# Turns over row groups and column halves in the mixer's small products, and another order in its tail

## The chip, the cores and the metric

The kernel runs on one core of one Trainium2 chip. The metric is the device time of an execution in microseconds (us), as the median of several runs on the same chip; a change is told as the ratio of two such times. The trace comes from one profiled execution of the same program.

## The reference: what is computed

One inference step of a two-layer hybrid decoder (model width 1024). 256 prompt tokens and 8 x 4 = 32 sample tokens go through the layers together, 288 columns in all. Each layer projects the normed input into three groups of heads, joins their outputs in one output projection, and adds a feed-forward part. In outline:

```python
def layer(x):
    z = rmsnorm(x) @ w_in
    zdn, zrw, zrt = split(z)
    o_dn = delta_group(zdn)       # gated DeltaNet, 6 heads x 64, chunks of 64 tokens
    o_rw = rwkv_group(zrw)        # RWKV-7, 6 heads x 64
    o_rt = retention_group(zrt)   # RetNet retention, 4 heads, keys 32, values 64
    x = x + concat(o_dn, o_rw, o_rt) @ w_out
    return x + (swiglu if layer 0 else moe_top2_of_8)(rmsnorm(x))

# inside rwkv_group: two low-rank products on 64 columns each
w = -softplus(-(w0 + tanh(wl) @ w2)) - 0.5
a = sigmoid(a0 + al @ a2)
# state update per token:  S <- S diag(w) + (S a) b^T + v k^T
# then per head: y = (y - mean) * rsqrt(mean((y - mean)^2) + eps) * ln_g + ln_b, the bonus, the gate

# inside retention_group, for each chunk of tokens
inner = ((q @ k^T) * dmask) @ v          # within the sequence
cross = (q * decay) @ state              # what the earlier state adds
state = state * decay + k^T @ v
# then the same norm per head, times rt_ln * silu(gate)
```

The sample tokens are eight sequences of four tokens, each with a state of its own; the prompt starts from a zero state. The new states are outputs too.

## The kernel before, in words

There is one program for each engine, written out by hand in order; semaphores join them (`wait(engine, signal, layer, number)` waits for a signal, `.then_inc` gives one). So the order of the work around the change is the order of the calls in each engine's program. No scheduler moves anything.

**Tiles.** Most activations stand feature by token: 128 partitions of features, 288 columns of tokens (`NT`). `TILES` splits the 288 tokens into 128, 128 and 32. `half(h)` is partitions 0 to 63 or 64 to 127, where a pair of 64-wide heads has its even and its odd head. A sample sequence has 4 columns (`DS`), and there are 8 of them (`NB`). `RW_K` (3, 4, 5) are the feature tiles of the RWKV outputs, `RT_KS` (6, 7) those of the retention outputs, and 0, 1, 2 those of DeltaNet, all in one tensor `OT`.

**TensorE (PE).** Every product is issued by the helper `mm` (lines 543 and 544), so nearly all of PE's work in the trace has line L544, and products are told apart by their tiles and shapes. A product reads its weights (`lhsT`) from some partitions and writes to some partitions of a PSUM bank: `w2a2[64:128, ...]` uses only the rows 64 to 127 of the array, `b[s, ...]` with `s` a half uses only 64 of its columns. The trace gives the tile as rows*columns: "64*128" is 64 rows and 128 columns. `fill` (L516) takes the next of 8 PSUM banks in a ring, and waits until its earlier reader has freed it. `tr` (line 558 in the profile) is a transpose.

The functions of PE that the change or the steps of the prediction touch:
- `lora` (L698): the two low-rank products. The y products (tokens by 384, one for each of the three token tiles) read partitions 0 to 63; the a products (128 features by 288 tokens, three) read partitions 64 to 127.
- `dn_prepare` (L726): small products over the two column halves in turn, three token tiles. It isn't changed.
- `rt_weights` (L996): scores of the retention heads, each head in its own group of 32 rows. It isn't changed.
- `rt_outputs` (L1022): retention's inner part for the prompt tokens and the sample tokens, four products for each of four heads; two heads share a bank.
- `rt_crossed` (L1037): retention's cross part of the sample tokens, 8 sequences x 4 heads, products of 32 rows by 64 columns with only 4 tokens.
- `sample_state` (L978): new states of the sample sequences, of DeltaNet (y = 0) and of RWKV (y = 1), for one pair of heads p; with y = 1 it has four products of 512 columns.
- `means` (L1063) and `variances` (L1068): sums over a head's features through a constant matrix; `variances` waits for VectorE's squares (`osq_ok`).
- `out_products` (L1074): products of the output projection for token tile t, block of output columns c (`WOUT_LOADS`: 320, 384, 320 columns) and a list of feature tiles. `out_projection` (L1087) orders them. `go_ahead` does those whose inputs are ready early, DeltaNet's, then retention's (behind `rtn_ok`); behind `rec_ok` come RWKV's, then whole blocks with the other calls of `sample_state` between.

**VectorE (DVE)** runs, at the end of the mixer (L2246 to L2254), `deviations(l, RT_KS)`, `rt_state`, `sample_chunks(l, 1)`, `rw_deviations`, `rt_normed`, `rw_normed`, `residual`. The deviations subtract the mean and give the squares. `rt_normed` (L1840) scales retention's outputs by the roots that ScalarE makes (`scaled`, with its operation on L1828), multiplies by the gate and gives `rtn_ok`. `rw_normed` does so for RWKV and gives `rec_ok`. `residual` (L1857) first decays the old sample states and adds the bank of `sample_state(l, 1, 0)`, then adds the first block of output columns.

**ScalarE (ACT)** makes the roots of retention, then those of RWKV (`head_roots`, L2477, called in L2603 and L2604).

**GpSimd (POOL)** writes the block-diagonal right sides for `sample_state` (the "spreads", L2736 to L2752). For the third pair it waits until PE has filled the bank of `sample_state` of the first pair (L2739, L2740), since it reuses that one's place. Behind the spreads it issues the store of the prompt's RWKV state (p_rw).

**SyncE (SP)** issues the loads of the weights; its program isn't changed.

Of the kernel before, what the change touches and what calls it, by code (L numbers as in the profile page):

```python
# [32 lines left out]
P = 128  # L33
# [150 lines left out]
def trunk(nc, x_in, consts, route_consts, pcol, rw_w2a2, rw_g2, rw_w0, ln_final, router, w_in, w_out, ffn, moe,  # L184
          conv_state, shift_state, dn_state, rw_state, rt_state,
          y_out, conv_out, shift_out, p_dn, p_rw, p_rt, s_dn, s_rw, s_rt):
    with ExitStack() as ctx:
# [459 lines left out]
        def _(pe):  # L647
# [50 lines left out]
            def lora(l):  # L698
                if l == 0:
                    pe.wait_ge(inputs, 32)  # L700
                wait(pe, lora_loaded, l, 2)
                wait(pe, lora_ok, l, 0)
                for t, (t0, n) in enumerate(TILES):
                    b, full = fill(pe, l, "y", t)
                    mm(pe, b[0:n, 0:384], zs[0:64, 9, t0:t0 + n], w2a2[0:64, :]).then_inc(full, 1)
                for f in range(3):
                    b, full = fill(pe, l, "a", f)
                    mm(pe, b[:, 0:NT], w2a2[64:128, f * P:(f + 1) * P], zs[64:128, 9, :]).then_inc(full, 1)

# [268 lines left out]
            def sample_state(l, y, p):  # L978
                wait(pe, UX_ok, l, y * 3 + p)
                b, full = fill(pe, l, y, "SS", p)  # L980
                for q in range(2):
                    h = 2 * p + q
                    s = half(h)[0]
                    flat = lambda k: spread_at(y, p, k).rearrange("p a b -> p (a b)")
                    if y:
                        mm(pe, b[s, :], nat[2][0:32, 3, h, :], flat(2 + q), stop=False)
                    i = mm(pe, b[s, :], nat[2][0:32, 1, h, :], flat(q), start=not y)
                i.then_inc(full, 1)
# [33 lines left out]
            def rt_outputs(l):  # L1022
# [3 lines left out]
                for p in range(2):  # L1026
                    b, full = fill(pe, l, "rto", p)
                    for hh in range(2):
                        h, s = 2 * p + hh, slice(64 * hh, 64 * hh + 64)
                        m = rt_products[:, h * 384:(h + 1) * 384]  # L1030
                        mm(pe, b[s, 0:P], rt_value(0, h), m[:, 0:P])
                        mm(pe, b[s, P:SEQ], rt_value(0, h), m[:, P:SEQ], stop=False)
                        mm(pe, b[s, P:SEQ], rt_value(1, h), m[:, SEQ:SEQ + P], start=False)
                        i = mm(pe, b[s, SEQ:NT], rt_value(2, h)[0:32, :], rs[0:32, 32 * h:32 * h + 32])
                    i.then_inc(full, 1)

            def rt_crossed(l):  # L1037
                wait(pe, rt_state_in, l, 0)
                for p in range(2):
                    b, full = fill(pe, l, "rtc", p)  # L1040
                    for hh in range(2):
                        h, s = 2 * p + hh, slice(64 * hh, 64 * hh + 64)
                        k4 = slice(32 * h, 32 * h + 32)
                        for x in range(NB):
                            i = mm(pe, b[s, DS * x:DS * (x + 1)], SSr[k4, x, :], rt_qd[k4, DS * x:DS * (x + 1)])
                    i.then_inc(full, 1)

# [39 lines left out]
            def out_projection(l):  # L1087
# [10 lines left out]
                go_ahead(1, 0, first)  # L1098
                sample_state(l, 1, 0)
                go_ahead(2, 0, first)  # L1100
                variances(l, 2, RW_K)
                wait(pe, rtn_ok, l, 0)
                go_ahead(0, 1, first + list(RT_KS))
                for t in range(3):
                    out_products(l, t, 0, ahead[t, 0][0], RT_KS)
                wait(pe, rec_ok, l, 0)
                for t in range(3):
# [302 lines left out]
        def _(dve):  # L1410
# [783 lines left out]
            for l in range(DEPTH):  # L2194
# [54 lines left out]
                rt_state(l)  # L2249
                sample_chunks(l, 1)  # L2250
                rw_deviations(l)
                rt_normed(l)
                rw_normed(l)
# [669 lines left out]
```

## Time and profile before

| what | value |
|---|---|
| median of the runs of before | 1882.81 us |
| the runs | 1881.41, 1882.81, 1885.12 us |
| span of the profiled execution | 1868.0 us |
| the span against the median | 14.8 us less; the execution's own device time isn't listed apart |
| PE busy, of the span | 1831.5 us, 98% |
| VectorE (DVE) busy | 467.7 us, 25% |
| ScalarE (ACT) busy | 249.1 us, 13% |
| GpSimd (POOL) busy | 90.3 us, 5% |
| the chain that ended last, by engine | PE 93%, DVE 4%, ACT 1% |

The span is the time between the first and the last instruction that the profiler recorded. All rows below belong to that one execution. "PE" in a row is a matmul, "PEld" a load of weights, which overlaps with matmuls. A row of the timeline puts neighbouring instructions of the same kind together: its start, the time from the start of the first to the end of the last, and how many they are (x6); the shape named is that of the first, others may be among them. "[0.29 <-DVE hT L1425]" behind a row says that the engine was idle for 0.29 us before it, and that VectorE's instruction of line 1425 on tile hT released it. In the windows, PEclk is the clock that TensorE was granted, as a share of full speed.

### The profile page before, as it was taken

The numbers are of one execution on the slowest core, as the hardware profiler recorded it, in microseconds if no ns is written. First come the engines' busy times: TensorE is split into PE (matmuls) and PEld (weight loads), VectorE is DVE, ScalarE is ACT, GpSimd is POOL, SyncE is SP. The second block draws the span as 40 slices with busy tenths as digits, with TensorE's granted clock in tenths as the row PEclk, the third lists the DMA queues.
The fourth block names the chain that finished last, engine by engine and source line by source line (L and its number), as shares of the span: only waits on it lengthen the run. The fifth ranks groups of instructions, "written<-read, shape, count | busy, mean of one in ns | idle before, by whom it ended". The sixth has DMA issues, their size and how long they took to land.

```text
span 1868.0 us, 38916 instructions
## 1 busy us (share of the span) xinstructions
PE 1831.5 (98%) x17940; PEld 1008.3 (54%) x17940; DVE 467.7 (25%) x1039; ACT 249.1 (13%) x570; POOL 90.3 (5%) x118
## 2 busy tenths in 40 slices
PE   7999999999999999999999999999999999999997
PEld 6778876666666777887573333333333333333332
DVE  2436644300000343664541001001000100110031
ACT  2342222100000244222210000000000000000001
POOL 0000012100000000001310000000000000000000
PEclk9999987999999999999889999999999999999999
DMA  7330022733320433001299999999999999999992
GB/s 245 102 105 3 4 66 65 302 123 134 136 114 1 131 102 105 3 3 67 65 369 376 405 402 415 403 422 415 405 419 399 420 402 423 419 404 415 414 414 96
DMA packets 66665, 453.65 MB, mean 243 GB/s; under 512 B 10208, under 2 KB 37152, under 8 KB 42048
## 3 DMA queue, kind: packets, MB, share of 16 engines
q1 hardware_dynamic: 60704, 431.43, 57.7%
q0 software_dynamic: 5376, 19.49, 2.8%
q8 instruction: 144, 2.36, 0.5%
q10 hardware_dynamic: 416, 0.16, 0.0%
q14 instruction: 25, 0.20, 0.0%
HBM read 441.47 MB, written 9.60 MB: 241 GB/s over the span
## 4 chain that ended last, share of the span: by engine, by line
PE 93%; DVE 4%; ACT 1%; issue 1%; DMA 0%; DVEq 0%; SPq 0%
PE bank L544 92%; PE bank L558 2%; DVE ring L1425 1%; DVE work L1425 1%; DVE hT L1425 1%; DMA X<-x_in_dram 0%; DVE X L1425 0%; DVE work L1428 0%; DVE AV L1760 0%; ACT ring L2367 0%; DVE hT L1828 0%; DVE hT L1852 0%; ACT work L2391 0%; ACT L2280 0%; ACT L2370 0%
## 5 line engine op out<-in xcount | busy, mean ns | idle before, releaser
L544 PE MATMUL bank<-ring,hT 128*32 128x512 f32 (+2 forms) x6336 | 624.4, 537 | 0.0
L544 PEld LDWEIGHTS bank<-ring,hT 128*32 128x32 f32 (+1 forms) x6336 | 224.8, 112 | 397.3 <-issue 385.0
L544 PE MATMUL bank<-hT,ring 128*128 128x288 f32 x1632 | 404.2, 407 | 1.7 <-DVEq L1478 1.5
L544 PE MATMUL bank<-ring,work 128*32 128x512 f32 (+4 forms) x3168 | 390.8, 569 | 0.0
L544 PEld LDWEIGHTS bank<-hT,ring 128*128 128x128 f32 x1632 | 308.4, 190 | 98.1 <-issue 13.8
L1425 DVE TENSOR_TENSOR work<-work,bank 128x384 f32<-128x384 f32 (+2 forms) x142 | 77.9, 560 | 763.9 <-ACT work L2512 501.0
L544 PEld LDWEIGHTS bank<-ring,work 128*32 128x32 f32 (+3 forms) x3168 | 129.6, 116 | 238.3 <-issue 235.1
L2512 ACT ACTIVATE work<-bank 128x512 f32<-128x512 f32 (+1 forms) x48 | 26.1, 544 | 548.2 <-PE bank L544 548.2
L544 PE MATMUL bank<-ring 64*64 64x64 f32 (+11 forms) x1152 | 77.0, 278 | 3.1 <-DVE SS L1425 2.7
L2276 ACT ACTIVATE ring<-bank 128x32 f32<-128x32 f32 (+7 forms) x144 | 41.2, 336 | 194.0 <-PE bank L544 168.6
L544 PEld LDWEIGHTS bank<-ring 64*64 64x64 f32 (+6 forms) x1152 | 53.8, 141 | 17.3 <-issue 13.0
L2120 DVE COPY hT<-bank 128x512 f32<-128x512 f32 x8 | 5.5, 692 | 226.4 <-PE bank L544 226.4
L544 PEld LDWEIGHTS bank<-work 64*64 64x64 f32 x1728 | 53.8, 138 | 6.2 <-issue 5.5
L544 PE MATMUL bank<-work 64*64 64x64 f32 x1728 | 56.4, 222 | 0.0
L2276 ACT ACTIVATE hT<-bank 128x192 f32<-128x192 f32 (+1 forms) x24 | 10.1, 420 | 325.2 <-PE bank L544 325.1
L562 POOL TENSOR_TENSOR ring<-ring,C 32x512 f32<-32x512 f32 x36 | 36.5, 1035 | 321.6 <-DVE ring L1425 266.2
L1425 DVE TENSOR_TENSOR ring<-ring 128x384 f32<-128x384 f32 (+5 forms) x40 | 27.0, 688 | 94.8 <-ACT ring L2276 79.1
L544 PE MATMUL bank<-C 128*128 128x128 f32 (+2 forms) x350 | 43.9, 273 | 0.0
L544 PE MATMUL bank<-work,ring 64*64 64x64 f32 (+1 forms) x1120 | 43.3, 226 | 0.4
L2488 ACT ACTIVATE work<-bank 128x288 f32<-128x288 f32 x22 | 9.0, 411 | 238.3 <-PE bank L544 238.3
L2776 POOL DMA_DIRECT2D y_rows<-hT x7 | 3.9, 554 | 752.1 <-DVE hT L2128 752.1
L544 PEld LDWEIGHTS bank<-C 128*128 128x128 f32 (+2 forms) x350 | 38.1, 183 | 2.9 <-issue 0.8
(257 smaller groups left out, 1072.2 us busy)
## 6 DMA issues: line engine op xcount, KB each, us to landing
ring<-moe_dram SPq DMA_DIRECT2D x168, 2048.0 KB, 11.6
ring<-ffn_dram SPq DMA_DIRECT2D x22, 1536.0 KB, 12.9
ring<-w_in_dram SPq DMA_DIRECT2D x18, 1536.0 KB, 6.5
ring<-w_out_dram SPq DMA_DIRECT2D x2, 1536.0 KB, 7.2
work<-w_out_dram SPq DMA_DIRECT2D x2, 1280.0 KB, 7.0
ring<-w_out_dram SPq DMA_DIRECT2D x2, 1280.0 KB, 10.3
ring<-w_in_dram SPq DMA_DIRECT2D x2, 1152.0 KB, 5.2
C<-consts_dram SPq DMA_DIRECT2D x1, 1912.5 KB, 15.9
```

What stands on the lines that cost most here:

```text
L544: return nc.tensor.matmul(out, lhsT, rhs, start=start, stop=stop, skip_group_check=True)
L558: return nc.tensor.transpose(out, in_, ident[0:n, 0:n])
L562: return eng.tensor_tensor(out, over(src, NB, 1), over(cst("bmask", rows=32), HD, 2), MUL)
L1425: return V.tensor_tensor(out, a, b, op)
L2120: V.tensor_copy(y_exp[:, 512:], banks[Y_BANKS[1]][:, :]).then_inc(y_ready, 1)
L2276: return A(out, in_, ACT.Copy)
L2488: A(silu_h[:, 0:n], banks[6][:, 0:n], ACT.Silu).then_inc(silu_done, 1)
L2512: A(hid_e[:, g, 0:n], banks[g][:, 0:n], ACT.Silu).then_inc(up_silu, 1)
L2776: pool.dma_start(to[at:at + CAP, 0:512], y_exp[0:CAP, 0:512]).then_inc(y_saved, 16)
```

## The change

It changes the order of some products on PE, and of two steps on VectorE. What is computed stays the same, and so does the number of products.
- `lora`: each a product is issued behind a y product, in place of three y products and then three a products.
- `rt_outputs`: the two heads of a bank take turns, product by product, in place of one head's four products and then the other's.
- `rt_crossed`: both banks are taken first; for each sample sequence the four heads follow each other, in place of eight sequences of one head at a time.
- `sample_state`: the two halves take turns (first both of the second kind of product, where there is one, then both of the first).
- `out_projection`: the variances of RWKV come directly behind the second go-ahead; the go-ahead of the second block of columns comes behind retention's columns of the first block; `sample_state(l, 1, 0)`, which was ahead of the third go-ahead, comes last before the wait for `rec_ok`.
- VectorE: `rt_normed` comes ahead of `rw_deviations`.

```diff
--- before.py
+++ after.py
@@ -703,9 +703,8 @@
                 for t, (t0, n) in enumerate(TILES):
                     b, full = fill(pe, l, "y", t)
                     mm(pe, b[0:n, 0:384], zs[0:64, 9, t0:t0 + n], w2a2[0:64, :]).then_inc(full, 1)
-                for f in range(3):
-                    b, full = fill(pe, l, "a", f)
-                    mm(pe, b[:, 0:NT], w2a2[64:128, f * P:(f + 1) * P], zs[64:128, 9, :]).then_inc(full, 1)
+                    b, full = fill(pe, l, "a", t)
+                    mm(pe, b[:, 0:NT], w2a2[64:128, t * P:(t + 1) * P], zs[64:128, 9, :]).then_inc(full, 1)
 
             def dn_sums(l):
 
@@ -978,13 +977,11 @@
             def sample_state(l, y, p):
                 wait(pe, UX_ok, l, y * 3 + p)
                 b, full = fill(pe, l, y, "SS", p)
+                flat = lambda k: spread_at(y, p, k).rearrange("p a b -> p (a b)")
+                for q in range(2 if y else 0):
+                    mm(pe, b[half(q)[0], :], nat[2][0:32, 3, 2 * p + q, :], flat(2 + q), stop=False)
                 for q in range(2):
-                    h = 2 * p + q
-                    s = half(h)[0]
-                    flat = lambda k: spread_at(y, p, k).rearrange("p a b -> p (a b)")
-                    if y:
-                        mm(pe, b[s, :], nat[2][0:32, 3, h, :], flat(2 + q), stop=False)
-                    i = mm(pe, b[s, :], nat[2][0:32, 1, h, :], flat(q), start=not y)
+                    i = mm(pe, b[half(q)[0], :], nat[2][0:32, 1, 2 * p + q, :], flat(q), start=not y)
                 i.then_inc(full, 1)
 
             def rt_rotated(l):
@@ -1025,25 +1022,28 @@
                 rs = keys.rearrange("p a b c -> p (a b c)")
                 for p in range(2):
                     b, full = fill(pe, l, "rto", p)
-                    for hh in range(2):
-                        h, s = 2 * p + hh, slice(64 * hh, 64 * hh + 64)
-                        m = rt_products[:, h * 384:(h + 1) * 384]
-                        mm(pe, b[s, 0:P], rt_value(0, h), m[:, 0:P])
-                        mm(pe, b[s, P:SEQ], rt_value(0, h), m[:, P:SEQ], stop=False)
-                        mm(pe, b[s, P:SEQ], rt_value(1, h), m[:, SEQ:SEQ + P], start=False)
+                    pair = [(2 * p + hh, slice(64 * hh, 64 * hh + 64)) for hh in range(2)]
+                    weights = lambda h, a: rt_products[:, h * 384 + a:h * 384 + a + P]
+                    for h, s in pair:
+                        mm(pe, b[s, 0:P], rt_value(0, h), weights(h, 0))
+                    for h, s in pair:
+                        mm(pe, b[s, P:SEQ], rt_value(0, h), weights(h, P), stop=False)
+                    for h, s in pair:
+                        mm(pe, b[s, P:SEQ], rt_value(1, h), weights(h, SEQ), start=False)
+                    for h, s in pair:
                         i = mm(pe, b[s, SEQ:NT], rt_value(2, h)[0:32, :], rs[0:32, 32 * h:32 * h + 32])
                     i.then_inc(full, 1)
 
             def rt_crossed(l):
                 wait(pe, rt_state_in, l, 0)
-                for p in range(2):
-                    b, full = fill(pe, l, "rtc", p)
-                    for hh in range(2):
-                        h, s = 2 * p + hh, slice(64 * hh, 64 * hh + 64)
-                        k4 = slice(32 * h, 32 * h + 32)
-                        for x in range(NB):
-                            i = mm(pe, b[s, DS * x:DS * (x + 1)], SSr[k4, x, :], rt_qd[k4, DS * x:DS * (x + 1)])
-                    i.then_inc(full, 1)
+                pair = [fill(pe, l, "rtc", p) for p in range(2)]
+                for x in range(NB):
+                    for h in range(RT_H):
+                        b, full = pair[h // 2]
+                        s, k4 = half(h)[0], slice(32 * h, 32 * h + 32)
+                        i = mm(pe, b[s, DS * x:DS * (x + 1)], SSr[k4, x, :], rt_qd[k4, DS * x:DS * (x + 1)])
+                        if x == NB - 1 and h % 2:
+                            i.then_inc(full, 1)
 
             def rt_prompt_state(l):
                 b, full = fill(pe, l, "rts")
@@ -1096,13 +1096,13 @@
                 wait(pe, dnn_ok, l, 0)
                 go_ahead(0, 0, first)
                 go_ahead(1, 0, first)
-                sample_state(l, 1, 0)
+                variances(l, 2, RW_K)
                 go_ahead(2, 0, first)
-                variances(l, 2, RW_K)
                 wait(pe, rtn_ok, l, 0)
-                go_ahead(0, 1, first + list(RT_KS))
                 for t in range(3):
                     out_products(l, t, 0, ahead[t, 0][0], RT_KS)
+                go_ahead(0, 1, first + list(RT_KS))
+                sample_state(l, 1, 0)
                 wait(pe, rec_ok, l, 0)
                 for t in range(3):
                     out_products(l, t, 0, ahead[t, 0][0], RW_K).then_inc(ahead[t, 0][1], 1)
@@ -2248,8 +2248,8 @@
                 deviations(l, RT_KS)
                 rt_state(l)
                 sample_chunks(l, 1)
+                rt_normed(l)
                 rw_deviations(l)
-                rt_normed(l)
                 rw_normed(l)
                 residual(l)
                 norm_outputs(l)
```

## Rows read from the trace of the kernel before

**Rows 1.** Chain of waits, in order of time: start us, us, engine, tile, line.

```profile
13.52 136.08 PE bank L544 x618
...
266.44 12.38 PE bank L544 x177
...
317.29 17.20 PE bank L544 x88
```

**Rows 2.** Timeline, `lora` of layer 0, PE and weight loads: start us, us, what.

```profile
72.25 2.31 PE L544 MATMUL bank<-w2a,work 64*128 64x384 f32 x6
...
73.73 0.13 PEld L544 LDWEIGHTS bank<-w2a,work 64*32 64x32 f32 x2 [0.55 <-issue]
...
74.49 1.72 PE L544 MATMUL bank<-work,w2a 64*128 64x288 f32 x6
...
76.14 0.51 PE L544 MATMUL bank<-hT,ring 128*128 128x288 f32 x1
```

**Rows 3.** Timeline of PE, the first records of `rt_weights`, layer 0.

```profile
252.30 0.93 PE L544 MATMUL bank<-ring 32*128 32x256 f32 x8
```

**Rows 4.** Timeline of PE, the first head of `rt_outputs`, layer 0.

```profile
268.64 1.89 PE L544 MATMUL bank<-ring 128*64 128x128 f32 x8
```

**Rows 5.** Timeline of weight loads: `dn_prepare` (two rows), `rt_outputs` (second and third head).

```profile
137.99 2.60 PEld L544 LDWEIGHTS bank<-C,ring 128*64 128x64 f32 x48 [0.39 <-issue]
...
140.76 0.78 PEld L544 LDWEIGHTS bank<-C,ring 32*64 32x64 f32 x24 [0.17 <-issue]
...
271.38 0.85 PEld L544 LDWEIGHTS bank<-ring 32*64 32x64 f32 x8 [0.17 <-issue]
...
272.40 0.85 PEld L544 LDWEIGHTS bank<-ring 32*64 32x64 f32 x8 [0.17 <-issue]
```

**Rows 6.** Windows: us, busy (x) of PE, PEld, DVE, ACT, POOL, PEclk, DMA, GB/s.

```profile
268.65:270.45 1.80, 1.80 (x9) 1.42 (x8) 0.64 (x3) 0.00 (x0) 0.00 (x0) 0.50 0.04 9
277.60:304.80 27.20, 25.75 (x251) 19.68 (x247) 10.21 (x25) 6.62 (x10) 7.92 (x8) 0.50 0.20 60
304.90:317.20 12.30, 12.10 (x49) 6.21 (x47) 5.93 (x11) 5.15 (x8) 5.70 (x6) 1.00 0.33 111
```

**Rows 7.** Timeline of PE, `rt_crossed`, layer 0.

```profile
273.52 3.19 PE L544 MATMUL bank<-ring,SSr 32*64 32x4 f32 x63
```

**Rows 8.** Timeline of PE, means, go-aheads, `sample_state`, variances, RWKV columns, `sample_state`.

```profile
298.88 3.22 PE L544 MATMUL bank<-hT,C 128*128 128x288 f32 x6 [0.55 <-DVE hT L1425]
301.89 4.88 PE L544 MATMUL bank<-work,hT 128*128 128x320 f32 x12
306.69 1.94 PE L544 MATMUL bank<-ring 32*64 32x512 f32 x8
...
309.23 1.72 PE L544 MATMUL bank<-ring,C 128*128 128x288 f32 x6
...
317.29 4.17 PE L544 MATMUL bank<-work,hT 128*128 128x320 f32 x18 [0.29 <-DVE hT L1425]
...
328.04 1.94 PE L544 MATMUL bank<-ring 32*64 32x512 f32 x8
```

**Rows 9.** Timeline of VectorE behind the retention products.

```profile
277.64 0.66 DVE L1657 SCALAR_TENSOR_TENSOR S<-S,decay,bank 128x64 f32<-128x64 f32 x3 [8.35 <-PE bank L544]
```

**Rows 10.** Timeline of VectorE: a deviation, the squares, `rt_normed`.

```profile
300.31 0.46 DVE L1425 TENSOR_TENSOR hT<-hT,bank 128x288 f32<-128x288 f32 x1 [1.69 <-PE bank L544]
...
302.69 1.17 DVE L1425 TENSOR_TENSOR ring<-hT 128x864 f32<-128x864 f32 x1
303.79 2.51 DVE L1828 SCALAR_TENSOR_TENSOR hT<-hT,PC,ring 128x288 f32<-128x288 f32 x2
306.33 0.76 DVE L1425 TENSOR_TENSOR hT<-hT,ring 128x576 f32<-128x576 f32 x1
```

**Rows 11.** Timeline of GpSimd's spreads around the tail.

```profile
300.92 5.06 POOL L562 TENSOR_TENSOR work<-ring,C 32x512 f32<-32x512 f32 x4
308.74 4.03 POOL L562 TENSOR_TENSOR ring<-ring,C 32x512 f32<-32x512 f32 x4 [2.76 <-PE bank L544]
```

## The prediction

> **What bounds the kernel now.** I read the chain of waits first: almost all of it is TensorE (PE), and nearly always one line, the helper through which every product is issued. Three of its pieces contain edited code: 136.08 us of unbroken PE work in the input projection, 12.38 around the retention products, 17.20 in the output projection [rows 1]. In such a piece a PE saving shortens the run, unless another wait ends there soon behind. So I ask of each edit, from the timeline: does PE already run these products side by side, and what is late next? The windows give the clock, VectorE's and GpSimd's timelines who waits.
>
> Every float32 product is two matmuls in the records; a "record" is one of them. Half clock is 1.2 GHz, full is 2.4.
>
> **Lora (lines 698 to 708).** Now the y group takes 72.25 to 74.49 (2.24 us) and the a group 74.49 to 76.14 (1.65 us): 3.89 in file [rows 2]. After the edit an a product follows each y product; y reads partitions 0 to 63, a reads 64 to 127, and their banks differ. That PE runs two row groups side by side over the same columns is in the trace: `rt_weights` issues heads in turn, each in its own 32-row group, and eight of its records, two heads, are over in 0.93 us [rows 3]. Four of them have 256 columns and four 128; in file, at the 0.109 per 128 columns of the next part, they would be 1.3 us before the last one drains. The third y product has another tile (64 by 32), and the loads show an idle 0.55 us at that change of shape [rows 2], so I let it run alone. Left is y's 2.24, the third a product, 1.65 / 3 = 0.55, and 0.13 for another change of shape: 2.92, so 0.97 us less a layer. Ends: 0 (nothing abreast) and 1.65 (all of a hidden). I take 0.97, by the row of two abreast. The piece of 136.08 us has no wait in it, so it passes on.
>
> **`rt_outputs`.** Four heads in file, each with three products of a 128 by 64 tile, then one of a 32 by 64 tile. The eight records of the first take 1.89 us [rows 4]. The 32-row loads of the second and third come at 271.38 and 272.40: 1.02 us a head at full clock [rows 5]. The first one ran at half clock (0.50, [rows 6]). The same 128 by 64 shape with alternating column halves stands in `dn_prepare`: 48 loads in 2.60 us, 0.054 each, so a round of two abreast takes 0.109 [rows 5], and a head's six in file would be 0.65 of its 1.02. So a pair in turns costs what one head costs now. Today the halves can't overlap, since the first head's 32-row product stands between them. New: 1.9 for the pair at half clock and 1.0 for the other, 2.9 in place of 4.9 (268.64 to 273.52, where the next group starts [rows 7]). Ends: 0 and that 2.0.
>
> **`rt_crossed`.** 63 of its 64 records (32 products) take 3.19 us [rows 7]; one head's eight products follow each other, and the next head starts near its end. After the edit the heads take turns, each in its own 32-row group, two per bank. The same 32 by 64 tile makes twelve rounds of two abreast in 0.78 us [rows 5], 0.06 a round with the edges off. Four abreast: 16 rounds, 0.96, and 0.1 at the ends: 1.05 us. Two abreast: 32 rounds, 1.95. In file: 64 by 0.058, 3.7, which is 0.5 worse than now. I take 1.05, because different row groups run abreast [rows 3] and no row limits that to two; the other ends are kept below.
>
> Together 8.0 us become 3.9: 4.1 less a layer. **What is late next:** VectorE idled 8.35 us for PE alone before it could go on at 277.64 [rows 9]; its own inputs to PE were done before. Behind it the same chain of PE, ScalarE, VectorE, PE runs, only earlier.
>
> **`sample_state`.** Its eight records take 1.94 us [rows 8]; 512 columns are four times 0.109, so that is four rounds of 0.43 and the drain: the halves overlap today. The new order is worth 0.
>
> The Trainium skill, page "TensorE: Matmul & The Clock Gate", section Part 3, says MATMULs run in "strict FIFO, no reordering". By it these eight records, in their order of today, would need seven rounds, 3.0 us and the drain; the trace has 1.94, and the measurement decides. By the same sentence `rt_crossed` would come to two abreast, and the sum to 8.5.
>
> **The tail (`out_projection`).** The same products in another order: PE's total stays. Removed: PE's idle 0.29 us before the RWKV columns [rows 8]. Added: one more change of tile shape, 0.17 us by the loads [rows 5]. Net gain 0.1 a layer.
>
> `rt_normed` goes ahead of `rw_deviations` on VectorE. It takes 2.51 + 0.76 us, part of it while GpSimd spreads [rows 10, 11]. VectorE is free at 298.9 at the latest, when its last addition releases the means [rows 8]. Started then (its roots are ready), it ends at 302.2; the deviations (three by some 0.46, as the one at 300.31) at 303.6, the squares (1.17) at 304.8. PE comes to the variance products when two go-aheads end, 306.7 (301.89 + 4.88 [rows 8]): 1.9 us to spare. Of the go-aheads 1.9 us fall behind 304.8, where the clock is full [rows 6]; at full clock the other 2.9 would be 1.5 less, and 0.4 is left. The means' 3.2 ahead of them would give 1.6 more. From the variances to `rec_ok` it is 8.0 us (309.23 to 317.29, where PE's wait for it ends [rows 8]), so `rec_ok` moves to 314.7. The products now between 306.69 and 317.0 (10.3 us) still come ahead of that wait, so PE reaches it last, and is the bound. Ends: +0.29, and -1.2 where both are at full clock and PE waits for the squares.
>
> Moved with `sample_state(1,0)`: its four products, and GpSimd's last four spreads, which wait for its bank. They slide from 308.74 to about 317, take 4.03 us, and their readers run at 328.04 [rows 8, 11]: 7 us to spare. The store of p_rw behind them slides too; nothing in the layer waits for it. VectorE's addition of that bank finds it late, but VectorE is 2.5 us ahead by then. No load on SP's queue is moved past.
>
> **Sum.** 2 x (0.97 + 4.1 + 0.1) = 10.3 us. The profiled execution spans 1868.0; launch and end lie outside it, and the median of the runs is 14.8 above. Taken from the median: 1882.8 - 10.3 = 1872.5. What a measurement can tell from no change is 0.2%, 3.8 us, about the spread of the runs of before (1881.41 to 1885.12).
>
> **Rivals.** (a) *Fewer abreast.* `rt_crossed` comes to two abreast: 0.9 less a layer, 1874.3. In file 2.65 less, 1877.8; and with lora not abreast either, 1879.7. For it: no row shows four 32-row groups at once, and heads 0 and 1 write one bank. Against: they do so today, and 64 records took less than 64 by 0.058.
>
> The Trainium skill, page "TensorEngine Tiling (Array Packing)", Gotcha 1, says different row tiles cannot use one PSUM bank at the same time. That speaks against this turn order. By it the time is (a)'s, 1874.3 to 1877.8.
>
> (b) *The time comes back at the variances.* PE waits 1.2 us a layer there, because VectorE does `rt_normed` first, under GpSimd, and the 0.1 is lost: 2 x 1.3 more, 1875.1. For it: only 0.4 to spare at full clock, from where it decides. Against: 1.9 as the clock is.
>
> (c) *Slower: the clock stays down.* It was half from 277.6 to 304.8 and full for the 12.3 us of columns behind [rows 6]; I take layer 1 to be alike. With the retention products over sooner, the sparse stretch begins sooner. If the clock came back only behind those columns, they would cost up to 25 us more in two layers: 1898. It decides from 10.3 us of columns at half clock, 5.2 a layer. Against: the means and go-aheads, at which it comes back now, stay.
>
> (d) *The clock falls well.* Means and go-aheads spent 6 us at half clock (298.88 to 304.8 [rows 6, 8]); at full they would take half, 3 less. An estimate of half as much for layer 1 makes it 1868.0.
>
> **How the numbers follow.** Forecast 0.68 (own range 1869.5 to 1875.5, by what the clock does), (a) 0.13, (b) 0.10, (c) 0.03, (d) 0.06. 1867.5 to 1878.0 takes in (a), (b) and (d); out are (c), lora in file, and noise. Faster: the forecast, (a), (b), (d), less some noise and lora in file: 0.92; same 0.05; slower 0.03.
>
> **What would show it.** Lora's twelve records end 2.9 us after their start. `rt_outputs` takes 2.8 to 3.1 us, `rt_crossed` 1.0 to 1.1, and VectorE's idle behind them falls to about 4. No wait at `rec_ok`; variances 2.5 us earlier; GpSimd's last spreads behind the second block. I am wrong if `rt_crossed` still takes 1.9 or more, if PE waits anew at the variances, or if the half-clock stretches grow by some 10 us.

## The result and the profile after

The changed kernel took 1859.81 us in the median of seven runs (1851.89 to 1863.25); beside them the kernel before took 1881.09 (1866.95 to 1885.12). The ratio is 0.9897, with a 95% interval of 0.9866 to 0.9929. So it is about 1% faster. Faster was the forecast, but the gain is about twice the forecast one (1872.5 / 1882.8 = 0.9945), and the median lies below the range.

One thing is needed to read these times: **the mean granted clock of PE differs from run to run of one and the same kernel.** In the runs of the kernel before, beside the experiments on five chips, it lay between 0.966 and 0.981 and the time between 1862.7 and 1885.5 us. They are 118; two that agree in time and clock count once, so 117 below. A mean clock c means that 2 x (1 - c) of the time was at half clock. A straight line through the 117 runs is

time = 1835.2 us + 0.393 x (us at half clock),

and the runs scatter about it with a standard deviation of 1.5 us. Where I say "at equal clock" below, I mean a kernel's distance from this line; the rest of its difference to the mean of before (1873.7 us, clock 0.9738) is "by clock". So "by clock" is read off a line. Kernels with a mean clock above 0.981 lie beyond its runs; among the runs of the other kernels, with clocks up to 0.986, the slope is 0.38, which moves no kernel by more than some 0.5 us.

The seven runs of before beside the changed kernel have a mean of 1879.2 us, 5.5 above that of the 117. Whether the chip or chance made them longer isn't shown. The gain in the means is 20.9 us against those seven, and 15.4 against the 117.

The retention products of layer 0 in the changed kernel's profile (span 1855.1 us); timeline of PE: start us, us, what.

```profile
266.82 3.06 PE L544 MATMUL bank<-ring 128*64 128x128 f32 x30
269.65 0.23 PE L544 MATMUL bank<-ring,SSr 32*64 32x4 f32 x3
269.71 0.22 PE L544 MATMUL bank<-ring 32*64 32x32 f32 x2
269.73 1.11 PE L544 MATMUL bank<-ring,SSr 32*64 32x4 f32 x61
270.77 0.34 PE L544 MATMUL bank<-ring 64*64 64x64 f32 x4
```

`rt_outputs` runs from 266.82 to 269.65, 2.83 us in place of 4.9 [rows 4, 7]; `rt_crossed` from 269.65 to 270.77, 1.12 us in place of 3.19 [rows 7]. Both are as forecast (2.9 and 1.05). For `rt_outputs` that is in part luck: the forecast had one pair at half and one at full clock, and here the clock was 0.53 from 266.8 to 269.2, nearly all of it at half. In layer 1 it was 0.50 throughout, and the two took 3.3 and 2.0 us. Lora, in the same view:

```profile
73.60 0.59 PE L544 MATMUL bank<-w2a,work 64*128 64x384 f32 x1
73.61 0.75 PE L544 MATMUL bank<-work,w2a 64*128 64x288 f32 x2
...
74.67 1.24 PE L544 MATMUL bank<-w2a,work 64*128 64x384 f32 x3
75.84 0.75 PE L544 MATMUL bank<-work,w2a 64*128 64x288 f32 x2
76.52 0.75 PE L544 MATMUL bank<-hT,ring 128*128 128x288 f32 x2
```

A y and an a product start 0.01 us apart, and the next work starts at 76.52: 2.92 us in place of 3.89 [rows 2], the forecast figure. VectorE's timeline behind the retention products:

```profile
271.77 0.66 DVE L1657 SCALAR_TENSOR_TENSOR S<-S,decay,bank 128x64 f32<-128x64 f32 x3 [4.24 <-PE bank L544]
```

Its idle time fell from 8.35 [rows 9] to 4.24, still for PE: nothing else came in between. Now the tail, PE and VectorE, layer 0 (the last PE row: layer 1):

```profile
287.37 1.70 PE L544 MATMUL bank<-hT,C 128*128 128x288 f32 x6 [0.55 <-DVE hT L1425]
288.90 3.39 PE L544 MATMUL bank<-work,hT 128*128 128x320 f32 x12
293.68 1.72 PE L544 MATMUL bank<-ring,C 128*128 128x288 f32 x6 [1.39 <-DVE ring L1425]
...
302.44 1.93 PE L544 MATMUL bank<-ring 32*64 32x512 f32 x8
304.30 4.17 PE L544 MATMUL bank<-work,hT 128*128 128x320 f32 x18
...
895.76 1.72 PE L544 MATMUL bank<-ring,C 128*128 128x288 f32 x6 [1.69 <-DVE ring L1425]
```

```profile
287.16 2.14 DVE L1828 SCALAR_TENSOR_TENSOR hT<-hT,PC,ring 128x288 f32<-128x288 f32 x2
289.33 1.48 DVE L1425 TENSOR_TENSOR hT<-hT,ring 128x576 f32<-128x576 f32 x1
290.73 1.42 DVE L1425 TENSOR_TENSOR hT<-hT,bank 128x288 f32<-128x288 f32 x3
292.18 1.44 DVE L1425 TENSOR_TENSOR ring<-hT 128x864 f32<-128x864 f32 x1
```

GpSimd's spreads in the same stretch:

```profile
285.72 4.46 POOL L562 TENSOR_TENSOR ring<-ring,C 32x512 f32<-32x512 f32 x4 [25.44 <-DVE ring L1425]
290.29 5.23 POOL L562 TENSOR_TENSOR work<-ring,C 32x512 f32<-32x512 f32 x4
```

The wait at `rec_ok` [rows 8] is gone, but PE now waits 1.39 and 1.69 us at the variances, for the squares. That is rival (b), in both layers. `sample_state`'s eight records take 1.93 us, 1.94 before [rows 8]: its new order is worth nothing, as forecast. The chain of waits shows the same (start us, us, what); where 12.38 us of PE stood around the retention products [rows 1] there are 7.76, and in the tail the chain now leads over VectorE's `rt_normed`, deviations and squares to the variances, and from there to the end of the output projection without a wait:

```profile
264.68 7.76 PE bank L544 x175
...
287.17 2.13 DVE hT L1828 x2
...
292.18 1.45 DVE ring L1425
293.68 27.80 PE bank L544 x130
```

Last, the windows that were half clock before [rows 6], cut where the clock changes now (columns as there):

```profile
271.00:279.00 8.00, 7.02 (x199) 6.32 (x195) 4.67 (x17) 0.94 (x4) 0.00 (x0) 1.00 0.02 5
279.00:286.50 7.50, 7.50 (x66) 4.70 (x65) 1.81 (x3) 4.21 (x6) 0.78 (x1) 0.54 0.00 0
286.50:293.00 6.50, 5.24 (x29) 3.54 (x25) 5.96 (x8) 1.74 (x3) 6.40 (x7) 1.00 0.76 237
...
859.60:886.90 27.30, 26.40 (x364) 21.48 (x362) 8.30 (x23) 4.04 (x9) 0.00 (x0) 0.50 0.01 2
```

In layer 0 the 27 us at half clock have shrunk to about 7; in layer 1 the profiled execution still has 27. Only runs can tell whether that is the kernel or chance.

### The profile page after: what moved, and what is told of

Same layout as the page of the kernel before. It is cut to its first block, busy times and chain, and to the rows that moved or that the text cites. A ratio compares the mean times of both kernels' runs of the same rounds, so it can differ in the third digit from the quotient of the medians.

```text
span 1855.1 us, 38918 instructions
## 1 busy us (share of the span) xinstructions
PE 1817.0 (98%) x17940; PEld 995.0 (54%) x17940; DVE 469.1 (25%) x1039; ACT 249.0 (13%) x570; POOL 91.5 (5%) x118
## 4 chain that ended last, share of the span: by engine, by line
PE 94%; DVE 5%; ACT 1%; issue 1%; DMA 0%; DVEq 0%
PE bank L544 92%; PE bank L558 2%; DVE ring L1425 1%; DVE work L1425 1%; DVE hT L1425 1%; DVE work L1428 0%; DVE X L1425 0%; DVE hT L1828 0%; DMA X<-x_in_dram 0%; DVE AV L1760 0%; ACT work L2391 0%; ACT L2280 0%; DVE work L2169 0%; ACT work L2539 0%; ACT stat L2280 0%
## 5 line engine op out<-in xcount | busy, mean ns | idle before, releaser
L544 PEld LDWEIGHTS bank<-hT,ring 128*128 128x128 f32 x1632 | 310.0, 191 | 97.5 <-issue 13.8
L544 PE MATMUL bank<-ring 64*64 64x64 f32 (+11 forms) x1152 | 72.1, 278 | 3.3 <-DVE SS L1425 2.7
L544 PEld LDWEIGHTS bank<-ring 64*64 64x64 f32 (+6 forms) x1152 | 49.3, 140 | 16.6 <-issue 12.3
```

What stands on the lines that cost most here:

```text
L544: return nc.tensor.matmul(out, lhsT, rhs, start=start, stop=stop, skip_group_check=True)
```

## The experiments

The theories. *Work:* each edit saves its own PE time, 10.3 us in all, and the rest is chance. *Clock:* an edit also changes how long PE is at half clock, and this gives the rest. All results, against the 117 runs of before (us; ± is a standard error, and that of a mean clock is 0.0003 to 0.0016; the ratio is the one on record against the runs of before on the same chip. It is not the quotient of the means, and differs from it by up to 0.0025):

| kernel | runs | mean us | clock | at equal clock | by clock | ratio (95%) |
|---|---|---|---|---|---|---|
| before | 117 | 1873.7 | 0.9738 | 0 | 0 | |
| the change | 7 | 1858.3 | 0.9789 | -7.8 ± 0.7 | -7.7 | 0.9897 (0.9866 to 0.9929) |
| the change (b_all) | 7 | 1857.2 | 0.9789 | -8.9 ± 0.7 | -7.7 | 0.9937 (0.9912 to 0.9962) |
| the change (g_all) | 6 | 1855.1 | 0.9810 | -7.8 ± 0.9 | -10.8 | 0.9885 (0.9843 to 0.9927) |
| a_lora | 12 | 1867.2 | 0.9768 | -2.1 ± 0.4 | -4.4 | 0.9956 (0.9937 to 0.9976) |
| f_lora_again | 12 | 1865.1 | 0.9778 | -2.6 ± 0.2 | -6.1 | 0.9958 (0.9936 to 0.9980) |
| f_lora_padded | 12 | 1873.5 | 0.9736 | -0.6 ± 0.4 | +0.4 | 1.0009 (0.9982 to 1.0035) |
| a_outputs | 12 | 1871.6 | 0.9729 | -3.5 ± 0.4 | +1.3 | 0.9989 (0.9964 to 1.0014) |
| a_crossed | 6 | 1857.6 | 0.9823 | -3.4 ± 0.9 | -12.8 | 0.9909 (0.9876 to 0.9943) |
| c_two | 12 | 1866.2 | 0.9777 | -1.7 ± 0.3 | -5.9 | 0.9965 (0.9937 to 0.9993) |
| d_thrice | 12 | 1874.1 | 0.9747 | +1.6 ± 0.4 | -1.2 | 1.0003 (0.9976 to 1.0030) |
| f_crossed_padded | 12 | 1862.0 | 0.9816 | -0.2 ± 0.4 | -11.6 | 0.9937 (0.9907 to 0.9967) |
| f_crossed_first | 6 | 1855.3 | 0.9818 | -6.4 ± 0.6 | -12.1 | 0.9907 (0.9874 to 0.9941) |
| a_tail | 12 | 1871.7 | 0.9750 | -0.3 ± 0.5 | -1.8 | 0.9981 (0.9957 to 1.0005) |
| e_all_but_crossed | 12 | 1863.6 | 0.9782 | -3.5 ± 0.4 | -6.6 | 0.9956 (0.9934 to 0.9979) |
| d_shift | 12 | 1876.4 | 0.9751 | +4.5 ± 0.5 | -1.8 | 1.0021 (0.9998 to 1.0044) |
| b_no_tail | 6 | 1852.8 | 0.9812 | -9.8 ± 0.3 | -11.1 | 0.9908 (0.9873 to 0.9943) |
| b_all_but_dve | 8 | 1852.7 | 0.9809 | -10.3 ± 0.6 | -10.7 | 0.9901 (0.9867 to 0.9935) |
| d_beats | 6 | 1850.7 | 0.9830 | -9.2 ± 0.4 | -13.8 | 0.9886 (0.9851 to 0.9921) |
| g_beats | 6 | 1852.2 | 0.9822 | -9.0 ± 1.2 | -12.6 | 0.9856 (0.9812 to 0.9900) |

### The parts alone

**Lora**, with the first part of the change's diff and nothing else:

```diff
-                for f in range(3):
-                    b, full = fill(pe, l, "a", f)
-                    mm(pe, b[:, 0:NT], w2a2[64:128, f * P:(f + 1) * P], zs[64:128, 9, :]).then_inc(full, 1)
+                    b, full = fill(pe, l, "a", t)
+                    mm(pe, b[:, 0:NT], w2a2[64:128, t * P:(t + 1) * P], zs[64:128, 9, :]).then_inc(full, 1)
```

> Only lora takes turns, all else as before. By the theory that each part saves its own PE time (work theory), lora's records end 0.97 us sooner in each layer, its twelve records taking 2.9 us in place of 3.9, and the median falls by 1.9 us (0.1%). By the rival, that the change's surplus of some 9 us over the sum is the clock and comes with an edit (clock theory), lora is far from the half-clock stretches, so the same 1.9. Over 5 us would speak against both.

2.1 us less at equal clock: the work is as forecast. But the clock rose too, by 4.4 us' worth, which neither theory expected of this edit: the mean is 6.5 us less, past the 5 that would speak against both.

**`rt_outputs`**, with that function of the change's diff alone:

```diff
-                    for hh in range(2):
...
+                    for h, s in pair:
+                        mm(pe, b[s, 0:P], rt_value(0, h), weights(h, 0))
...
```

> Only rt_outputs takes turns. Work theory: 2.0 us less a layer, 2.9 in place of 4.9 from its first record to the first of rt_crossed, 4.0 us in all, with the mean granted clock as in the kernel before. Clock theory, where this edit carries it: some 8 to 14 us less, and a mean granted clock higher by 0.003 to 0.005.

3.5 us less at equal clock (4.0 forecast), and no better clock (0.9729), so that the time itself hardly changed: 1871.6 against 1873.7.

**`rt_crossed`**, with that function alone:

```diff
-                for p in range(2):
...
+                for x in range(NB):
+                    for h in range(RT_H):
...
```

> Only rt_crossed takes turns over four row groups. Work theory: 2.1 us less a layer (1.1 in place of 3.2), 4.2 us in all, with the mean granted clock as before. Clock theory, where this edit carries it: some 8 to 14 us less, and a mean granted clock higher by 0.003 to 0.005.

At equal clock it gives 3.4 ± 0.9 (4.2 forecast). The clock is 0.9823, and of the 16 us less, 12.8 come by clock. Alone it gives as much as the whole change. Its windows over the stretches that were half clock before:

```profile
277.40:291.10 13.70, 13.70 (x189) 9.74 (x184) 4.72 (x13) 4.35 (x7) 0.58 (x1) 0.63 0.01 2
881.60:891.80 10.20, 9.65 (x45) 6.87 (x45) 4.34 (x8) 4.41 (x7) 7.87 (x8) 0.50 0.51 157
```

A clock of 0.63 over 13.70 us is some 10 us at half clock, where layer 0 before had 27; in layer 1 it is 10 in place of 24, as the kernel before shows:

```profile
881.70:905.60 23.90, 22.45 (x240) 17.43 (x237) 7.54 (x22) 6.62 (x10) 4.94 (x5) 0.50 0.09 21
```

**The tail**, on PE and VectorE:

```diff
-                sample_state(l, 1, 0)
+                variances(l, 2, RW_K)
                 go_ahead(2, 0, first)
-                variances(l, 2, RW_K)
...
+                rt_normed(l)
                 rw_deviations(l)
-                rt_normed(l)
```

> Only the order of the tail, on PE and on VectorE. As predicted: 0.1 us less a layer, so no difference. By the wait of 1.4 to 1.7 us that PE shows at the variances in the changed kernel's profile: 1.2 to 1.5 us more a layer where the clock is full there, 2.4 to 3 in all, and nothing where the means run at half clock. Clock theory, where the tail carries it: 5 to 10 us less by a clock that comes back before the means, at about 285 to 290 us in layer 0 in place of 304.9.

No difference, as predicted. In layer 0 of its profile the means ran at half clock, PE came late, and did not wait; in layer 1 they ran at full clock, and PE waited 1.58 us (layer 0 first, then layer 1):

```profile
304.35 3.22 PE L544 MATMUL bank<-hT,C 128*128 128x288 f32 x6 [0.55 <-DVE hT L1425]
307.36 3.47 PE L544 MATMUL bank<-work,hT 128*128 128x320 f32 x12
310.67 1.62 PE L544 MATMUL bank<-ring,C 128*128 128x288 f32 x6
...
906.41 1.69 PE L544 MATMUL bank<-hT,C 128*128 128x288 f32 x6 [0.56 <-DVE hT L1425]
...
912.92 1.72 PE L544 MATMUL bank<-ring,C 128*128 128x288 f32 x6 [1.58 <-DVE ring L1425]
```

So the wait hangs on the clock of the means, within one and the same execution.

### The whole, and the tail undone

**The change again**, no edit:

> The changed kernel itself, on the chip and in the minutes of its parts. The parts alone, set against the kernel before at the same mean granted clock, gave 2.2 us (lora), 3.7 (outputs), 3.2 (crossed) and 0.4 (tail): 9.5 us less if they add up, less the wait at the variances where the clock is full: 7 to 9.5 us less at equal clock. Clock theory: a mean granted clock of 0.978 to 0.982 against 0.974 before, which gives another 6 to 12 us; so a median some 14 to 19 us below that of before. If the surplus was chance: 8 to 10 us below, with a clock as before.

8.9 less at equal clock and 7.7 by clock, with a mean clock of 0.9789: as the clock theory has it. The better clock isn't chance.

**Without VectorE's new order:**

```diff
-                rt_normed(l)
                 rw_deviations(l)
+                rt_normed(l)
```

> The changed kernel with VectorE's old order (deviations of RWKV ahead of rt_normed). By the wait that the changed kernel shows at the variances (1.39 us in layer 0, 1.69 in layer 1, at full clock): it is gone, rt_normed is still ready when PE comes to the retention columns, so 2.5 to 3.1 us less than the changed kernel at equal clock. By the rival, that the wait comes back at the retention columns (rtn_ok) or at the RWKV columns (rec_ok): 0 to 1 us less.

The wait at the variances is gone, and part of it comes back at the retention columns, as the timeline of PE shows:

```profile
292.44 1.70 PE L544 MATMUL bank<-hT,C 128*128 128x288 f32 x6 [0.55 <-DVE hT L1425]
293.97 3.39 PE L544 MATMUL bank<-work,hT 128*128 128x320 f32 x12
297.20 1.62 PE L544 MATMUL bank<-ring,C 128*128 128x288 f32 x6
298.75 0.74 PE L544 MATMUL bank<-work,hT 128*32 128x320 f32 x6
300.04 3.08 PE L544 MATMUL bank<-work,hT 128*128 128x320 f32 x12 [0.54 <-DVE hT L1425]
...
308.33 1.08 PE L544 MATMUL bank<-work,hT 128*128 128x320 f32 x3
```

From the means to the RWKV columns it is 15.89 us (292.44 to 308.33); in the changed kernel 16.93 (287.37 to 304.30). So 1.0 us less a layer; at equal clock the runs give 1.4 to 2.5 less in all, with a standard error of 0.9. Between the two expectations.

**Without the tail:** lora, both retention functions and `sample_state` of the change; the diff of `out_projection` and VectorE's order left out.

> Lora, both retention parts and sample_state changed; the tail as before on both engines. At full clock the old tail waits for rec_ok (1.02 us in the run with crossed alone), the new one for the variances (1.39 and 1.69 us): so 0.5 to 1.5 us less than the changed kernel at equal clock, if the tail's new order costs more than it gives. As predicted (the tail gives 0.1 a layer): 0.2 more. Mean granted clock as with the whole change, if the retention part carries the clock.

At equal clock 0.9 to 2.0 us less than the change, with a standard error of 0.8. The pieces point the same way. The old tail's piece at full clock is in the run with `rt_crossed` alone: means at 292.23, RWKV columns at 308.41, 16.18 us, against 16.93. So the tail's new order costs more than it gives once the clock is full there.

```profile
292.23 1.70 PE L544 MATMUL bank<-hT,C 128*128 128x288 f32 x6 [0.55 <-DVE hT L1425]
...
308.41 4.17 PE L544 MATMUL bank<-work,hT 128*128 128x320 f32 x18 [1.02 <-DVE hT L1425]
```

**Without `rt_crossed`:** all of the change but that function.

> The whole change without the turns in rt_crossed. At equal clock: 2.6 (lora) and 4.0 (outputs) less, the tail between 0.8 less and 1 more: 5 to 7 us less than before. If it is rt_crossed that brings the clock (it alone came to a mean of 0.982): the mean granted clock is 0.973 to 0.977, as with the other parts alone (0.977, 0.973, 0.975), and the median falls by 4 to 10 us. If the clock comes with any shortening of the retention part: 0.979 or more, and 13 us or more.

A miss on both sides: clock 0.978, 10 us less. So `rt_crossed` isn't the only part that moves the clock; and without it the rest gives only 3.5 at equal clock, where 5 to 7 were expected. The parts' gains by clock don't add up either: 12.8 us by `rt_crossed` alone and 6.6 by the rest without it, but 7.7 to 10.8 by the whole.

### What moves the clock

**Two abreast:**

```diff
-                    for hh in range(2):
-                        h, s = 2 * p + hh, slice(64 * hh, 64 * hh + 64)
-                        k4 = slice(32 * h, 32 * h + 32)
-                        for x in range(NB):
+                    for x in range(NB):
+                        for hh in range(2):
+                            h, s = 2 * p + hh, slice(64 * hh, 64 * hh + 64)
+                            k4 = slice(32 * h, 32 * h + 32)
```

> Only rt_crossed changed, and there only two heads of a bank take turns: two abreast. Its 64 records take 1.9 to 2.1 us (before 3.2, four abreast 1.1), 1.1 us less a layer, 2.2 in all at equal clock. Clock: if the clock comes back sooner because this sparse work is shorter, the mean granted clock lies between the 0.974 of before and the 0.982 of four abreast; if it is a matter of where the later stages fall in time, it can be as with four abreast or as before.

**Four abreast, three times over:**

```diff
-                for x in range(NB):
+                for again, x in [(again, x) for again in range(3) for x in range(NB)]:
...
-                        if x == NB - 1 and h % 2:
+                        if again == 2 and x == NB - 1 and h % 2:
```

> Only rt_crossed changed, in turns over the four heads, and all its products issued three times over; its records take some 3.3 us, as long as in file. At equal clock as before (0.2 us a layer more or less). If the clock came back sooner because this sparse work is shorter, or because what follows comes earlier: mean granted clock 0.974 as before, no gain. If it is that four row groups at work at once keep the clock up: 0.980 or more, and 8 to 12 us less than before.

**One product a head:**

```diff
-                        for x in range(NB):
-                            i = mm(pe, b[s, DS * x:DS * (x + 1)], SSr[k4, x, :], rt_qd[k4, DS * x:DS * (x + 1)])
+                        for x in range(1):
+                            i = mm(pe, b[s, 0:DS * NB], SSr[k4, x, :], rt_qd[k4, 0:DS * NB])
```

> As before, but rt_crossed has one product a head in place of eight: the first sequence's state for all 32 sample tokens, so the states of the other seven sequences are left out. It takes some 0.5 us in place of 3.2: 2.7 less a layer, 5.4 at equal clock. If a shorter sparse stretch brings the clock: 0.982 or more, as with four abreast (1.1 us). If it is the four row groups: 0.974 to 0.976.

The products of `rt_crossed` in the timeline of PE, layer 0, four abreast, then two, then three times over, then one product a head, one fence for each kernel:

```profile
273.23 1.03 PE L544 MATMUL bank<-ring,SSr 32*64 32x4 f32 x60
```

```profile
273.58 1.75 PE L544 MATMUL bank<-ring,SSr 32*64 32x4 f32 x62
```

```profile
273.02 3.23 PE L544 MATMUL bank<-ring,SSr 32*64 32x4 f32 x188
```

```profile
273.26 0.26 PE L544 MATMUL bank<-ring,SSr 32*64 32x32 f32 x4
...
273.34 0.24 PE L544 MATMUL bank<-ring,SSr 32*64 32x32 f32 x4
```

So in a row by length: some 0.3 us (one product a head), clock 0.982; 1.1 us, 0.982; 1.8 us, 0.978; 3.2 us in file (before), 0.974; 3.2 us in turns, 0.975. In these kernels the clock goes with the length of this piece, not with the number of row groups at work: three times over, four row groups are at work for 3.2 us, and the clock is that of before. The standard errors of these clocks are some 0.001. Where the piece is shorter, the work behind it also comes sooner; the next run keeps that work in its place. (`c_two` gave 1.7 of the 2.2 us expected at equal clock, `f_crossed_first` 6.4 of 5.4. `d_thrice` costs 1.6 us at equal clock, where 0.2 a layer was expected; in layer 1 of its profile PE stands idle for 1.00 us among these products, at 882.0, with no wait shown.)

**Dense products behind it.** Does the short piece itself count, or only that the work behind it comes sooner?

```diff
                     rt_crossed(l)
+                    beats(pe, 8)
```

> Turns in rt_crossed alone, with eight dense 128x128 products right behind it, about the 2.1 us that it saves, so that what follows comes when it came before. At equal clock as before, within 0.5 us. If the clock comes from the sparse work being short: mean granted clock 0.980 to 0.984, 11 to 14 us less at most by clock. If it comes from the later stages being earlier: 0.974.

The eight products fill just the time saved:

```profile
272.99 1.03 PE L544 MATMUL bank<-ring,SSr 32*64 32x4 f32 x60
273.95 2.05 PE L544 MATMUL bank<-C 128*128 128x128 f32 x16
```

At equal clock nothing is left of the gain (-0.2), and still the clock is 0.9816 and the kernel 11.8 us faster than before. So the earlier place of the later stages is not needed for what `rt_crossed` gains. The padding is itself dense work, so it may help the clock too; that isn't told apart here, as no run fills the time saved without work on PE. `rt_outputs` alone is only half a counterpart: it takes 3.5 us less in two layers at equal clock, leaves `rt_crossed` in file, and has no better clock; but in layer 0 of its profile the clock stayed at half from `rt_outputs` on, and `rt_crossed` took 5.76 us there:

```profile
273.51 5.76 PE L544 MATMUL bank<-ring,SSr 32*64 32x4 f32 x64
```

**A shift of everything:**

```diff
                 wait(pe, lora_ok, l, 0)
+                beats(pe, 10)
```

> As before, with ten dense 128x128 products (which write nothing that is read) ahead of lora in each layer: all that follows comes 2.2 to 2.5 us later, the retention part is untouched. At equal clock 4.4 to 5 us more. If the place of the later stages in time is what moves the clock: mean granted clock off 0.974 by 0.003 or more, to either side. If only the retention part's own length or form does: 0.973 to 0.975.

4.5 us more at equal clock, the cost of the products themselves; the clock 0.9751, at the upper edge of what "only the retention part" allowed, and not the 0.003 off that the place in time asked for.

**Lora again, and lora padded** (the diff of lora above; the second with `beats(pe, 4)` ahead of it):

> Lora's turns alone once more, on a later chip. If the 0.977 of its first twelve runs belongs to the kernel: again 0.976 to 0.978, 5 to 7 us less than before. If it was chance: 0.974 and 2 us less. At equal clock 2.0 to 2.5 us less in either case.

> Lora's turns, with four dense 128x128 products ahead of them, so that all that follows comes when it came before. At equal clock 0 to 0.4 us off the time of before. If lora's clock comes from the place of the later stages in time (1 us earlier in a layer): 0.974 here, and 0.977 in the run without the padding. If it comes from lora's products: 0.977 here too.

Lora's clock is real (0.9768, then 0.9778) and goes away when four dense products put the later stages back to their old place (0.9736; at equal clock -0.6 ± 0.4). So it isn't lora's turns as such, and by the expectation it is the place in time. Why 1 us earlier does this, and 2 us later (`d_shift`) or 2 us earlier from the retention part on (`a_outputs`) does not, stays open.

### A further version

The change with VectorE's old order, and four dense products whose results nobody reads, before PE's wait in RWKV's last prompt chunk:

```diff
                     if not y:
                         beats(pe, (0, 2, 4, 4)[c])
+                    elif c == 3:
+                        beats(pe, 4)
```

> The best version so far (the change with VectorE's old order) with four dense 128x128 products (read by nobody) in the 0.9 us in which PE waits for VectorE ahead of RWKV's last prompt chunk. Cost at most 0.5 us a layer at equal clock, as the gap covers them. If the clock answers to what the array does in this sparse stretch: fewer us at half clock (mean 0.983 or more against 0.981) and 2 to 6 us less. If not: 0 to 1 us more, clock 0.981.

```profile
277.63 1.05 PE L544 MATMUL bank<-C 128*128 128x128 f32 x8
```

They take 1.05 us, and 1.1 us in two layers at equal clock; the clock rises from 0.9809 to 0.9830, 3.1 us. In the means that is 2.0 ± 2.3 us less, so a gain by the four products isn't shown. Then beside the change, on one chip:

> The whole change once more, on one chip with the version below. If its clock belongs to the kernel: mean granted clock 0.977 to 0.981 and, at equal clock, 8 to 9 us less than before; 14 to 18 us less in the mean of the runs.

> The change with VectorE's old order and the four dense products. If its clock belongs to the kernel: 0.982 to 0.984 and 5 to 8 us less than the whole change on the same chip. If not: 0 to 2 us less.

On that chip the medians are 1849.1 and 1854.1, the means 2.9 ± 3.6 us apart, and the intervals of the ratios overlap. With the earlier runs on other chips (`d_beats`, `b_all`) the means are 1851.4 ± 1.6 (12 runs) and 1856.2 ± 1.0 (13): 4.8 us less, which is two and a half standard errors. How much of it is the four products and how much VectorE's order was not run side by side.

## Why the prediction was right and wrong

**Right: the work.** Lora was forecast at 1.9 us in all and gave 2.1 and 2.6 at equal clock; `rt_outputs` 4.0, measured 3.5; `rt_crossed` 4.2, measured 3.4 ± 0.9 and by its own rows of layer 0, at full clock, 2.1 a layer. Rival (a) fell: four row groups run abreast, 61 records in 1.11 us, two heads in one bank. The rule of the Trainium skill's page "TensorEngine Tiling (Array Packing)", Gotcha 1, that different row tiles cannot use one bank at the same time, shows no cost here: two abreast took 1.75 us, four 1.03. No slide of GpSimd's spreads or of the store was felt.

**Wrong: the tail, by a mis-sized term.** The sum went by "1.9 us to spare"; the bound -1.2, rival (b) with 0.10, is what came, as 1.39 and 1.69. A new wait at the variances was also one of the prediction's signs of being wrong. The clock was full from the means on, and two terms were longer: `rt_normed` took 2.14 + 1.48 us in place of 2.51 + 0.76, and the squares 1.44 in place of 1.17. GpSimd now spreads from 285.72 on, over the whole of it; that this is the reason isn't shown, since the squares had GpSimd beside them before, too [rows 10, 11]. The price in the piece is 0.75 us a layer where a gain of 0.1 was forecast. With it, 10.3 becomes 8.6; the three measurements at equal clock are 7.8, 8.9 and 7.8.

**Wrong: the clock, the step that made the range fail.** The sum, "1882.8 - 10.3 = 1872.5", put it at nothing twice: the change moves the clock, and the runs of one kernel differ by it. From 1872.5 to the mean of 1858.3 it is 9.1 less for the base (1873.7 over 117 runs), 7.7 less by clock, and 2.5 more for the work (7.8 in place of 10.3). Rival (d) named the first effect, priced it at 4.5 us from the means and go-aheads alone, and gave it 0.06. It measured 7.7, 7.7 and 10.8. The turns of `rt_crossed` alone bring it: what was at half clock for 27 us behind them in layer 0 was so for about 10 in that run, and about 7 in the whole change. But lora alone brings 4.4 and 6.1, and the change without `rt_crossed` 6.6; so how the whole change's gain by clock divides among its parts, and why the clock moves, stay open. In rival (c) I had the coupling with the retention products with the wrong sign.

**Wrong: the base.** "The profiled execution spans 1868.0; launch and end lie outside it, and the median of the runs is 14.8 above." In the changed kernel's profiled execution, time and span differ by 1.75 us (1856.85 and 1855.1). So the profiled execution of before took about 1869.8, and the other 13 us go with the clock: 0.975 there, 0.966 to 0.970 in runs of 1881 to 1885 us. The gap by itself didn't say so. But it was a sign, before any run, that executions of this kernel may differ by 0.7%; read so, the range would have been wider and (d) likelier.

## What to carry to other kernels

Small products in different row groups or column halves should be issued in turns where they don't run side by side yet: the sum of rounds by the cost of one round was right within 0.4 us a layer for each part, at equal clock. Where a stretch runs at half clock, price an edit ahead of it twice, once by its own time and once by how long PE stays at half clock behind it; here the second was as large as the first. These runs can measure that second price; none gives a way to foretell it. And before a span is set against a median, look at what lies outside it: a gap many times the launch (here 14.8 us against 1.75) can mean that runs differ, and then kernels are compared by the mean over many runs, with the clock beside it.

## What the runs showed of the hardware

Four row groups of the array work side by side on two banks: 1.03 / 60 = 0.017 us a record, against 1.75 / 62 = 0.028 two abreast and 3.19 / 63 = 0.051 in file. With eight dense products in the time saved, the kernel is 11.8 us faster than before (1862.0 against 1873.7); at equal clock it is as fast as before (-0.2 ± 0.4), and the granted clock is 0.9816 against 0.9738. And a microsecond of delay in lora, 200 us ahead of the long half-clock stretch, moved the mean clock from 0.977 or 0.978 to 0.974; the runs don't show why.
